# A hybrid diffusion step on one Trainium2 core: expert weights loaded as nine pages of 14336 bytes per partition in place of eighteen of 7168

### Which function is being tuned?

```python
def swiglu(h, wg, wu, wd):
    return (jax.nn.silu(h @ wg) * (h @ wu)) @ wd

def moe_swiglu(h, router, wg, wu, wd):
    logits = (h @ router).astype(jnp.float32)
    top_v, top_i = lax.top_k(logits, TOP_K)
    w = jax.nn.softmax(top_v, axis=-1)
    gate = jnp.sum(jax.nn.one_hot(top_i, N_EXPERTS, dtype=jnp.float32) * w[..., None], axis=-2).astype(h.dtype)
    y = jnp.zeros_like(h)
    for e in range(N_EXPERTS):
        y = y + gate[..., e:e + 1] * swiglu(h, wg[e], wu[e], wd[e])
    return y
```

### Which lines change?

On the host, gate and up weights are packed into one array, `moe_gate_up`, with the axes expert, half, kt, partition, (gate, up), 1792 columns. One page then holds gate and up of a block side by side: 3584 floats, 14336 bytes on each partition, in one run. A down page is 3.5 rows of a partition in place of 1.75, so a half has four of them. A half has 12 pages, the stage 192, each of 1792 KB; there are nine slots of twice the size, and the matmuls read the same numbers from them in the same order. A gate/up page is counted as used once for both parts, and TensorE waits once for both. The first loads come in another order, and each slot has a semaphore of its own (before, some shared those of the ring). The spill path reads from the new array.

```diff
-MOE_ORDER = (5, 8, 9, 10, 11, 12, 13, 14, 15, 16, 6, 7, 0, 1, 2, 3, 4, 17)
+MOE_ORDER = (2, 4, 5, 6, 7, 3, 0, 1, 8)
...
+def pack_gate_up(gate, up):
+
+    e, d, f = gate.shape[1:]
+    parts = [w.reshape(e, d // P, P, 2, f // 2).transpose(0, 3, 1, 2, 4) for w in (gate, up)]
+    return np.stack(parts, 4)
...
-    DOWN_PAGES = CHUNKS * D // HW
+    SW = 2 * HW
+    DOWN_PAGES = CHUNKS * D // SW
...
-            keys = [(kind, n, kt) for kt in range(KT) for kind in ("gate", "up")]
-            counted = keys[:-2]
+            keys = [("gate_up", n, kt) for kt in range(KT)]
...
-        at_moe = CCOL["masks"][0]
+        at_moe = CCOL["masks"][0] + 256
...
-            at = at_moe + HW * MOE_ORDER[moe_page_at[key] % MOE_SLOTS]
-            return arena[:, at:at + HW]
+            at = at_moe + SW * MOE_ORDER[moe_page_at[key] % MOE_SLOTS]
+            return arena[:, at:at + SW]
...
-                    rows = io["moe_w_down"][0][one, half, :].rearrange("e (p r) n -> p (e r n)", p=P)
-                    src = rows[:, HW * j:HW * j + HW]
+                    rows = io["moe_w_down"][0][one, HW * half:HW * half + HW, :].rearrange("e (p r) n -> p (e r n)", p=P)
+                    src = rows[:, SW * j:SW * j + SW]
                 else:
-                    w = io["moe_w_gate" if kind == "gate" else "moe_w_up"][0]
-                    src = w[one, P * j:P * j + P, half].rearrange("e p n -> p (e n)")
+                    src = io["moe_gate_up"][one, half, j].rearrange("e p w n -> p (e w n)")
...
             load_moe_page(0)
             sp.wait_ge(a_out, 4 * L)
-            for m in (1, 2, 3):
-                load_moe_page(m)
+            load_moe_page(1)
             sp.wait_ge(mix_turned, NS * L)
             sp.wait_ge(stored, 16 * stores_per_layer * L)
-            for m in (4, 5, 6, 7, 8):
+            for m in (2, 3, 4):
                 load_moe_page(m)
+            wait_ring_used(5)
+            load_moe_page(5)
+            wait_ring_used(0, 1)
+            load_moe_page(6)
+            wait_ring_used(2)
+            load_moe_page(7)
             sp.wait_ge(gate_spread, 2 * L)
-            load_moe_page(9)
-            wait_ring_used(5)
-            for m in (10, 11):
-                load_moe_page(m)
-            wait_ring_used(0)
-            load_moe_page(12)
-            wait_ring_used(1)
-            for m in (13, 14):
-                load_moe_page(m)
-            wait_ring_used(2)
-            for m in (15, 16):
-                load_moe_page(m)
             sp.wait_ge(xs_added[1], 2 * (2 * L - 1))
-            load_moe_page(17)
+            load_moe_page(8)
...
-                    for w, kind in enumerate(("gate", "up")):
-                        if t == 0:
-                            wait_moe_page(pe, (kind, n, kt))
+                    key = ("gate_up", n, kt)
+                    if t == 0:
+                        wait_moe_page(pe, key)
+                    for w in range(2):
                         for g in range(4):
+                            at = HW * w + GW * g
...
-                        if t == TILES_AT[n // 2] - 1 and kt < KT - 1:
-                            ins.then_inc(moe_used, 1)
                     if kt == KT - 1:
                         ins.then_inc(gu_done, 1)
+                    elif t == TILES_AT[n // 2] - 1:
+                        ins.then_inc(moe_used, 1)
...
-                    per_page = HW // QUARTER
+                    per_page = SW // QUARTER
```

More of the change, by code:

```diff
@@ L92, in hybrid_step @@
     D_FF = io["ffn_w_gate"].shape[-1]
-    E, D_FFE = io["moe_w_gate"].shape[1], io["moe_w_gate"].shape[-1]
+    E, D_FFE = io["moe_w_down"].shape[1], io["moe_w_down"].shape[2]
     H = 4
@@ L108, in hybrid_step @@
     assert len(TILES_AT) == E and sorted(RANK_AT) == list(range(E)) and RANK_AT[0] == 0 and RANK_AT[-1] == E - 1
-    DOWN_PAGES = CHUNKS * D // HW
-    assert GW <= 512 and HW % P == 0 and CHUNKS * D % HW == 0 and HW % QUARTER == 0
+    SW = 2 * HW
+    DOWN_PAGES = CHUNKS * D // SW
+    assert GW <= 512 and HW % P == 0 and CHUNKS * D % SW == 0 and SW % QUARTER == 0 and HW % 256 == 0
     pages = []
@@ L145, in hybrid_step @@
         if stage == "gu":
-            keys = [(kind, n, kt) for kt in range(KT) for kind in ("gate", "up")]
-            counted = keys[:-2]
+            keys = [("gate_up", n, kt) for kt in range(KT)]
         else:
             keys = [("down", n, j) for j in range(DOWN_PAGES)]
-            counted = keys[:-1]
         moe_pages += keys
-        for key in counted:
+        for key in keys[:-1]:
             moe_used_at[key] = len(moe_used_at) + 1
@@ L177, in hybrid_step @@
         at_gates = at_params + n_params
-        assert at_moe + MOE_SLOTS * HW <= at_gates + NS * D
+        assert at_moe + MOE_SLOTS * SW <= at_gates + NS * D
         arena = sb("arena", [P, at_gates + 2 * NS * D])
@@ L345, in hybrid_step @@
         loaded = [sem(f"page_loaded_{i}") for i in range(SLOTS)]
-        ring_sem = {0: 3, 1: 4, 10: 5, 12: 0, 13: 1, 15: 2}
-        moe_loaded = [loaded[ring_sem[i]] if i in ring_sem else sem(f"moe_loaded_{i}") for i in range(MOE_SLOTS)]
-        ring_loads = [len(range(ring_sem[i], n_pages, SLOTS)) if i in ring_sem else 0 for i in range(MOE_SLOTS)]
+        moe_loaded = [sem(f"moe_loaded_{i}") for i in range(MOE_SLOTS)]
         moe_used = sem("moe_used")
@@ L450, in moe_slot @@
         def moe_slot(key):
-            at = at_moe + HW * MOE_ORDER[moe_page_at[key] % MOE_SLOTS]
-            return arena[:, at:at + HW]
+            at = at_moe + SW * MOE_ORDER[moe_page_at[key] % MOE_SLOTS]
+            return arena[:, at:at + SW]
         def wait_moe_page(eng, key):
             m = moe_page_at[key]
-            eng.wait_ge(moe_loaded[m % MOE_SLOTS], 16 * (ring_loads[m % MOE_SLOTS] + m // MOE_SLOTS + 1))
+            eng.wait_ge(moe_loaded[m % MOE_SLOTS], 16 * (m // MOE_SLOTS + 1))
         SCATTER_BANKS = ((2, 3, 4, 5), (0, 1, 6, 7))
@@ L519, in _ @@
                 sp.dma_start(target(key), source(key)).then_inc(loaded[n % SLOTS], 16)
-            gate_v = io["moe_w_gate"][0].rearrange("e (k p) n -> e p k n", p=P)
-            up_v = io["moe_w_up"][0].rearrange("e (k p) n -> e p k n", p=P)
             down_v = io["moe_w_down"][0].rearrange("e (b p) n -> e p b n", p=P)
@@ L528, in expert_source @@
                     return down_v[bass.ds(e, 1), :, FF * i:FF * i + FF, :].rearrange("e p b n -> p (e b) n")
-                w = gate_v if kind == "gate" else up_v
-                return w[bass.ds(e, 1), :, :, 256 * i:256 * i + 256].rearrange("e p k n -> p (e k) n")
+                half, at = divmod(256 * i, HW)
+                return io["moe_gate_up"][bass.ds(e, 1), half, :, :, int(kind == "up"), at:at + 256].rearrange("e k p n -> p (e k) n")
             expert_at = [0]
@@ L544, in load_moe_page @@
                     find_expert(n // 2)
-                one, half = bass.ds(expert_at[n // 2], 1), slice(HW * (n % 2), HW * (n % 2) + HW)
+                one, half = bass.ds(expert_at[n // 2], 1), n % 2
                 if kind == "down":
-                    rows = io["moe_w_down"][0][one, half, :].rearrange("e (p r) n -> p (e r n)", p=P)
-                    src = rows[:, HW * j:HW * j + HW]
-                else:
-                    w = io["moe_w_gate" if kind == "gate" else "moe_w_up"][0]
-                    src = w[one, P * j:P * j + P, half].rearrange("e p n -> p (e n)")
+                    rows = io["moe_w_down"][0][one, HW * half:HW * half + HW, :].rearrange("e (p r) n -> p (e r n)", p=P)
+                    src = rows[:, SW * j:SW * j + SW]
+                else:
+                    src = io["moe_gate_up"][one, half, j].rearrange("e p w n -> p (e w n)")
                 sp.dma_start(moe_slot(moe_pages[m]), src).then_inc(moe_loaded[m % MOE_SLOTS], 16)
@@ L1349, in tile_step @@
                 def tile_step(n, t, kt):
-                    for w, kind in enumerate(("gate", "up")):
-                        if t == 0:
-                            wait_moe_page(pe, (kind, n, kt))
+                    key = ("gate_up", n, kt)
+                    if t == 0:
+                        wait_moe_page(pe, key)
+                    for w in range(2):
                         for g in range(4):
+                            at = HW * w + GW * g
                             ins = mm(ps[32 * g:32 * g + 32, 2 * t + w, 0:GW], e_h[:, kt, 32 * t:32 * t + 32],
-                                     moe_slot((kind, n, kt))[:, GW * g:GW * g + GW], start=(kt == 0), stop=(kt == KT - 1))
-                        if t == TILES_AT[n // 2] - 1 and kt < KT - 1:
-                            ins.then_inc(moe_used, 1)
+                                     moe_slot(key)[:, at:at + GW], start=(kt == 0), stop=(kt == KT - 1))
                     if kt == KT - 1:
                         ins.then_inc(gu_done, 1)
+                    elif t == TILES_AT[n // 2] - 1:
+                        ins.then_inc(moe_used, 1)
                 def gate_up_half(n):
@@ L2287 @@
```

(4 more changed lines are left out.)

### Where does the old version spend its time?

One profiled execution on the slowest core, in us unless ns is written; L12 is line 12 of the kernel. 1 busy time (PEld: TensorE's weight loads), 2 busy tenths in 40 slices (PEclk: granted clock), 3 DMA queues, 4 the chain that ended last, 5 costly groups with the idle time before them and its releaser, 6 DMA issues.

```text
span 1573.8 us, 30855 instructions
## 1 busy us (share of the span) xinstructions
PE 1469.0 (93%) x14068; PEld 804.0 (51%) x14069; DVE 299.8 (19%) x652; ACT 160.7 (10%) x374; POOL 123.6 (8%) x206
## 2 busy tenths in 40 slices
PE   4999899999999998999999998999999878999995
PEld 0877447777778774454543443334434322333443
DVE  0256421000012565131110000101100000110132
ACT  1222231000012223210000000000000000000000
POOL 6031203000000310010000000000000000000100
PEclk7999899999999988999999998999999999999997
DMA  9647936444425466679999999999999999999991
GB/s 336 204 157 285 388 128 208 145 159 161 160 80 188 164 238 214 243 311 408 405 416 416 404 417 405 416 416 407 416 416 406 415 417 404 417 416 415 416 375 65
DMA packets 120930, 490.19 MB, mean 311 GB/s; under 512 B 10422, under 2 KB 56150, under 8 KB 114646
## 3 DMA queue, kind: packets, MB, share of 16 engines
q1 hardware_dynamic: 113436, 469.32, 76.4%
q0 software_dynamic: 7360, 18.85, 3.4%
HBM read 477.87 MB, written 10.26 MB: 310 GB/s over the span
## 4 chain that ended last, share of the span: by engine, by line
PE 71%; DMA 18%; DVE 5%; SPq 3%; ACT 2%; issue 1%; POOL 0%; DVEq 0%; POOLq 0%
PE ps L1355 21%; DMA arena<-in_moe_w_up 16%; PE ps L1393 14%; PE ps L1208 9%; PE ps L870 7%; PE ps L1216 4%; PE ps L1174 4%; SPq L552 3%; PE ps L818 3%; DMA arena<-in_w_mod 1%; PE ps L852 1%; PE ps L1188 1%; PE ps L1196 1%; DVE o_scratch L1809 1%; PE ps L917 1%
## 5 line engine op out<-in xcount | busy, mean ns | idle before, releaser
L1355 PE MATMUL ps<-arena,scratch 128*32 128x448 f32 x5632 | 550.2, 548 | 39.7 <-DMA arena<-in_moe_w_up 27.9
L1355 PEld LDWEIGHTS ps<-arena,scratch 128*32 128x32 f32 x5632 | 184.7, 111 | 398.3 <-issue 323.5
L1393 PE MATMUL ps<-arena,scratch 128*32 128x256 f32 x4928 | 271.3, 379 | 2.1 <-DMA arena<-in_moe_w_down 2.1
L1393 PEld LDWEIGHTS ps<-arena,scratch 128*32 128x32 f32 x4928 | 158.2, 110 | 114.3 <-DMA arena<-in_moe_w_down 5.3
L870 PE MATMUL ps<-arena,hT 128*128 128x256 f32 (+1 forms) x704 | 153.5, 376 | 0.0
L2131 DVE TENSOR_TENSOR scratch<-scratch,ps 128x448 f32<-128x448 f32 x44 | 27.3, 621 | 605.6 <-ACT scratch L1684 605.6
L1208 PE MATMUL ps<-hT,arena 128*128 128x256 f32 x640 | 141.1, 379 | 0.0
L870 PEld LDWEIGHTS ps<-arena,hT 128*128 128x128 f32 x704 | 130.6, 190 | 17.8 <-issue 1.1
L1208 PEld LDWEIGHTS ps<-hT,arena 128*128 128x128 f32 x640 | 121.6, 190 | 24.2 <-issue 8.6
L1684 ACT ACTIVATE scratch<-ps 128x448 f32<-128x448 f32 x44 | 24.0, 545 | 615.5 <-PE ps L1355 615.5
L818 PE MATMUL ps<-arena 128*32 128x512 f32 x384 | 56.6, 694 | 9.6 <-DMA arena<-in_w_mod 9.6
(11 more groups left out here) (385 smaller groups left out, 841.6 us busy)
## 6 DMA issues: line engine op xcount, KB each, us to landing
arena<-in_moe_w_gate SPq DMA_DIRECT2D x128, 896.0 KB, 24.6
arena<-in_moe_w_up SPq DMA_DIRECT2D x128, 896.0 KB, 24.5
arena<-in_moe_w_down SPq DMA_DIRECT2D x128, 896.0 KB, 24.1
arena<-in_w_mod SPq DMA_DIRECT2D x48, 1024.0 KB, 6.7
arena<-in_w_in SPq DMA_DIRECT2D x20, 1024.0 KB, 6.7
arena<-in_ffn_w_gate SPq DMA_DIRECT2D x11, 1024.0 KB, 5.3
arena<-in_ffn_w_up SPq DMA_DIRECT2D x11, 1024.0 KB, 8.0
arena<-in_ffn_w_down SPq DMA_DIRECT2D x11, 1024.0 KB
```

What stands on the lines that cost most here:

```text
L1355: ins = mm(ps[32 * g:32 * g + 32, 2 * t + w, 0:GW], e_h[:, kt, 32 * t:32 * t + 32], moe_slot((kind, n, kt))[:, GW * g:GW * g + GW], start= ...
L1393: ins = mm(y_part(q, t), e_hidT[n % 2][:, t, 32 * r:32 * r + 32], moe_slot(("down", n, j))[:, QUARTER * i:QUARTER * i + QUARTER], start=(n ...
```

### How long did it take before?

| | |
|---|---|
| median of 3 executions | 1574.21 us |
| lowest, highest | 1571.68, 1580.55 us |
| the profiled execution's own time | 1575.83 us |
| its span, first to last instruction | 1573.8 us |
| mean granted clock of TensorE | 0.970 |

### What happened to the run time?

Change in run time: -0.78%.

The changed kernel takes 1560.64 us (median of five executions, 1560.41 to 1561.83), the kernel before 1574.21 us (1571.68 to 1580.55): a ratio of 0.9922, 95% interval 0.9905 to 0.9940. That is 13.6 us less, 0.8%; forecast were 1563 us and a faster kernel.

A forecast was written before the change was run, and what follows sets the result against it. The prediction took the expert stage's page stream over the DMA engines, nearly balanced with TensorE, as the bound up to the last gate/up page. 12.6 - 0.75 = 11.9 us off gave 1563 us on the median's scale, range 1550 to 1577 us.

The forecast's parts named there:

- The bound: Expert stage: two nearly equal limits, TensorE and the page stream; the stream decides up to the last gate/up page.
- What can be given back: Gate/up matmuls: TensorE's 39.7 us of idle time is the most a faster stream returns, but for small clock gains.
- c: Overhead of one DMA packet in the page stream: taken as 8 ns, between 5.0 and 17.2 ns, saving 12.6 us.
- the lone loads: Loads of `w_in` and `w_mod`, 1.05 MB each, standing alone: 53.5 and 49.0 us of engine time, giving 5.0 ns a packet.
- The sum: Whole kernel: 12.6 us saved by fewer packets less 0.75 us for whole pairs, 11.9 us off.
- Waiting for pairs: Last gate/up page: gate and up land together, so 8 more matmul records remain after it, a cost of 0.75 us.
- nine slots: Page slots in the expert stage: larger slots come free later, but loads in flight hide it; taken as 0.
- first loads: Re-ordered loads ahead of the expert stage: last issued at 671.47, first needed 36 us after 687.8; hidden.
- SP's issues: SP queue: half as many address computations and issues; SP isn't late with 25 us of loads in flight, so 0 us.
- That length doesn't matter: Rival for the page stream: bytes set the rate or long runs are cut; only 0.75 us left, 1575 us; chance 0.18.
- Late instructions: Rival: TensorE's code fetches take up to twice as long beside longer packets; slower, up to 1596 us; chance 0.10.
- Lost lead: Rival: coarser slots lose two new pages of lead, 8.8 us, at the short experts; 1573 us, no change; chance 0.04.

The follow-up runs named there:

- two-run kernel: Changed kernel with every page laid out as two runs of 7168 bytes per partition instead of one of 14336: 1573.98 us, ratio 0.9994 to the kernel before.
- kernel with a two-tile expert last: Changed kernel with the second expert of two tiles moved from position 5 to the last, 7: 1558.30 us; beside the changed kernel on one chip, 1555.62 us.

### Why was the prediction right?

**The bound.** That the stream sets the end up to the last pages, in spite of TensorE's 93%, is shown from both sides: with more work for TensorE the change is worth nothing (1587.89 against 1588.79 us), and with shorter runs alone the time goes up packet by packet.

One reading was too broad: the DMA share is not 1.02 in every stretch. From 687.8 to 742 it is 0.92 (0.93 in the changed kernel); it is 1.02 from 742 on.

**What can be given back.** I read the 39.7 us of idle time in gate/up as the most that a faster stream can return, but for small gains of the clock. The gain stayed far under that. But idle time over gate/up and down fell by only 1.7 us (39.7 + 2.1 to 32.1 + 8.0), while the busy time of gate/up fell by 11.1 us, so what I set aside as small is most of what the two profiles show. The two-run kernel, with nearly the busy time of the changed one, shows the same gain as idle time. In a stage that the stream sets, TensorE's slack is idle time and slowly done matmuls together, and how it is divided differs between executions.

**The price of a packet.** c was taken as 8 ns between 5.0 and 17.2 ns. The three kernels that change nothing but the run length give 9.5, 10.0 and 10.4 ns by the medians and 8.8, 9.7 and 8.1 ns by the stages; the engine time of the two profiles gives 11.2 ns. So 8 ns lies at the low edge of what was measured on the path, and the lone loads were the nearer end, as chosen.

**The sum.** 12.6 - 0.75 = 11.9 us was forecast for the stage, 12.2 us came. The 12.6 us can be read where TensorE waits for the last gate/up page, in the kernel with a two-tile expert last, which streams the same pages. There it comes 1493.18 - 686.29 = 806.9 us after the stage's start; in before it is 1507.22 - 687.80 = 819.4 us. That is 12.5 us sooner, 8.0 ns for each packet as the prediction counts them.

In the changed kernel itself the page that binds is that of half 13, not the last one. To it the stage takes 1382.92 - 685.84 = 697.1 us in place of 706.1 us: 9.0 us less, where 10.9 us were worked out for this place (6.7 ns a packet in place of 8). Then the 2.0 us of waits are gone, as said there, and one thing was not in the sum: after the wait at 1393.93 the kernel before did 72 records in 8.45 us, where after the wait at 1507.22 they took 6.97 us; the changed kernel does 80 in 7.72 us. Those 1.5 us outweigh the 0.75 us for the pair. 9.0 + 2.0 + 1.5 - 0.75 is 11.8 us; the other 0.4 us I could not place.

The granted clock accounts for the 1.5 us. These are the windows of the 72 slow records of before, of its 72 fast ones, and of the 80 of the changed kernel (columns as above):

```profile
1393.93:1402.38 8.45, 8.45 (x76) 2.61 (x80) 3.17 (x4) 1.09 (x2) 0.00 (x0) 0.82 1.02 417
1507.22:1514.19 6.97, 6.97 (x76) 2.49 (x80) 3.15 (x4) 1.09 (x2) 0.00 (x0) 1.00 1.02 419
```

```profile
1382.92:1390.64 7.72, 7.72 (x84) 2.76 (x88) 3.15 (x4) 1.09 (x2) 0.00 (x0) 1.00 1.00 421
```

8.45 us x 0.82 is 6.9 us, the time at full clock. In windows of 0.5 us the clock stands at 0.50 (1.2 of 2.4 GHz) from about 1393.7 to 1396.9, after TensorE had idled 1.13 us, done eight records and idled 1.23 us again. In the changed kernel it stays at 1.00 after one wait of 2.41 us; in the two-run kernel the 80 records after a wait of 3.37 us take 9.40 us at 0.82. Why it fell in the one place and not in the other is not shown.

**Waiting for pairs, nine slots, first loads, SP's issues** were put at 0.75 us and otherwise at nothing. The kernel with two runs has all four and is at 0.9994 of before, with a stage of 863.7 us against 863.6 us. Single amounts under about 3 us can't be told from this.

**The rivals.** That length doesn't matter falls with the two-run kernel; the Trainium skill's 512 B for line rate ("DMA: Bandwidth & Descriptors", section "Specifications") is contradicted once more, by 397 GB/s at 3584 bytes against 424 at 14336. Late instructions: each fetch takes about 1.1 us beside the long packets, where up to twice the time was feared, and TensorE is busy for all of 1400 to 1500. Lost lead: from 742 on the DMA share stays at 1.00 and more, and from issue to landing it takes about as long around 850 as before (12.7 us), and more around 1020 (25.6 us before):

```profile
arena<-in_moe_gate_up SPq DMA_DIRECT2D x5, 1792.0 KB, 13.1
...
arena<-in_moe_gate_up SPq DMA_DIRECT2D x7, 1792.0 KB, 33.7
```

The bound of some 425 GB/s for a core that streams alone (the Trainium skill, "HBM Reference", section "Specifications") gave 16 us; the stream reached 424, and 428 GB/s with 28672-byte runs, a little above that figure.

**What was luck.** Some 2 us of the measured 13.6 us may belong to where the stage starts in each execution (682 to 688.5 us in the profiles here), which no step of the prediction spoke of. That the stage came so near to 11.9 us is luck in part too: at the page that binds the saving was 1.9 us too small, and the clock behind it made up 1.5 us. The mean granted clock goes with the time of an execution: before ran from 0.966 (1580.4 us) to 0.977 (1570.5 us and more). The executions of before on record with 0.976 took 1570.5 to 1571.0 us, those of the changed kernel with 0.976 took 1560.4 to 1562.0 us, about 10 us less. So some 3 us of the 13.6 us, an estimate from these few executions, go with the clock; whether the change raises it or the executions happened to differ is open.

### What carries over to other kernels?

Where a stretch shows a DMA share of 1 and TensorE waits for pages in it, the length of the contiguous run is a lever even far above a kilobyte: a packet cost some 8 to 10 ns of the stage here at every length from 3584 to 14336 bytes, so the gain of a longer run can be estimated as packets saved / 16 x that price, and halves with each doubling. It counts only for loads that end on the path, up to the last one that is waited for; larger pages take it back where they cost preloaded bytes (8.4 us here for four pages of 0.9 MB not there when the stage begins, 2.1 us each). Once the stream sets the end, put the work with the fewest matmuls per byte last; here that gave 4 us of the stage.

### What did the runs show that was not expected?

Seven slots in place of nine cost 10.1 us of the stage although the DMA engines stood at 1.00 and more from 742 to 904: memory for pages loaded ahead of a stream-bound stage is worth the transfer time of what it holds (8.4 us), and the rest was a lower clock behind the last wait. And the same stage length came with different shares of busy and idle time: the two-run kernel took as long as the kernel before with 541.6 us of busy gate/up matmuls in place of 550.2 us, and waited that much longer. The granted clock was lower in some stretches of before (0.97; 0.95 from 904 to 1000, where the two-run kernel had 1.00), which goes with it.
